# A fused mixer and mixture-of-experts layer on one core: transposes of h and router logits placed elsewhere in the output-projection loop

**Profile.** One profiled execution on the slowest core, in us unless ns is written; L12 is line 12 of the kernel. 1 busy time (PEld: TensorE's weight loads), 2 busy tenths in 40 slices (PEclk: granted clock), 3 DMA queues, 4 the chain that ended last, 5 costly groups with the idle time before them and its releaser, 6 DMA issues.

```text
span 459.0 us, 8982 instructions
## 1 busy us (share of the span) xinstructions
PE 411.0 (90%) x3554; PEld 335.9 (73%) x3554; DVE 232.1 (51%) x528; ACT 191.0 (42%) x284; POOL 164.2 (36%) x109
## 2 busy tenths in 40 slices
PE   7999999999999999999999899996508999869873
PEld 7899999999999899999967566563204656536741
DVE  3579999999999944784475212211200122102014
ACT  4774556758987759446274112130100301201004
POOL 6689888882989985007140000000000000000001
PEclk9999999999999999999999999998957999979998
DMA  8986787853555477958987999999999999999982
GB/s 268 299 240 210 272 273 274 276 182 111 122 199 188 151 274 276 355 196 320 364 328 302 371 427 388 399 421 411 421 422 420 420 422 419 421 419 421 414 320 91
DMA packets 58159, 143.52 MB, mean 313 GB/s; under 512 B 4820, under 2 KB 43740, under 8 KB 46856
## 3 DMA queue, kind: packets, MB, share of 16 engines
q1 hardware_dynamic: 58104, 142.96, 82.2%
q10 hardware_dynamic: 16, 0.00, 0.0%
HBM read 141.91 MB, written 1.05 MB: 311 GB/s over the span
## 4 chain that ended last, share of the span: by engine, by line
PE 60%; SPq 17%; DMA 13%; DVE 4%; issue 3%; ACT 1%; POOLq 0%; DVEq 0%; ACTq 0%
PE ps L1404 15%; PE ps L1402 15%; PE ps L1403 15%; SPq L460 10%; PE ps L1620 6%; DMA ring<-in_w_down 4%; DMA ring<-in_w_up 4%; SPq L478 4%; PE ps L1667 4%; DMA ring<-in_w_gate 3%; SPq L456 3%; DMA ring<-in_w_in 2%; PE ps L1450 2%; PE ps L1596 1%; PE ps L1571 1%
## 5 line engine op out<-in xcount | busy, mean ns | idle before, releaser
L620 POOL TENSOR_TENSOR ring_r<-ring,ring_r 128x1024 fp32r<-128x1024 f32 x58 | 146.8, 2567 | 57.1 <-ACT ring_r L673 57.1
L1402 PE MATMUL ps<-u_hi,ring_r 128*128 128x256 f32 x368 | 104.4, 284 | 1.9 <-issue 1.0
L1404 PE MATMUL ps<-u_hi,ring_r 128*128 128x256 f32 x368 | 104.1, 283 | 0.0
L1403 PE MATMUL ps<-u_lo,ring_r 128*128 128x256 f32 x368 | 103.2, 280 | 0.0
L1001 DVE SCALAR_TENSOR_TENSOR ps<-cpad,par,ps 128x256 f32<-128x256 f32 x232 | 92.0, 476 | 1.1 <-ACT ps L700 1.1
L1620 PE MATMUL ps<-ring,xslot 128*32 128x256 f32 (+1 forms) x704 | 56.9, 423 | 28.5 <-DMA ring<-in_w_gate 17.9
L633 POOL TENSOR_TENSOR hres<-xslot,ring 128x512 f32<-128x512 f32 x1 | 1.3, 1267 | 213.9 <-ACT xslot L907 213.9
L673 ACT ACTIVATE ring_r<-ring 128x2048 fp32r<-128x2048 f32 x35 | 67.1, 1916 | 17.1 <-DMA ring<-in_w_rnn_out 8.9
L1402 PEld LDWEIGHTS ps<-u_hi,ring_r 128*128 128x128 f32 x368 | 69.1, 188 | 2.3 <-issue 2.2
L1403 PEld LDWEIGHTS ps<-u_lo,ring_r 128*128 128x128 f32 x368 | 70.0, 190 | 0.0
L1620 PEld LDWEIGHTS ps<-ring,xslot 128*32 128x32 f32 (+1 forms) x704 | 33.1, 128 | 50.3 <-issue 19.5
(11 more groups left out here) (275 smaller groups left out, 734.2 us busy)
## 6 DMA issues: line engine op xcount, KB each, us to landing
ring<-in_w_up SPq DMA_DIRECT2D x28, 1024.0 KB, 15.0
ring<-in_w_in SPq DMA_DIRECT2D x24, 1024.0 KB, 5.7
ring<-in_w_gate SPq DMA_DIRECT2D x16, 1024.0 KB, 7.9
ring_high<-in_w_down SPq DMA_DIRECT2D x12, 1024.0 KB, 17.8
ring<-in_w_down SPq DMA_DIRECT2D x12, 1024.0 KB, 11.0
ring_high<-in_w_gate SPq DMA_DIRECT2D x8, 1024.0 KB, 14.5
extra<-in_w_gate SPq DMA_DIRECT2D x8, 1024.0 KB, 18.1
ring<-in_w_down SPq DMA_DIRECT2D x16, 512.0 KB, 18.0
```

The costliest lines, as they stand in the source:

```text
L620: gp.tensor_tensor(ring_r[:, MIX_SLOT + k % SEG, cols], ring[:, MIX_SLOT + k % SEG, cols], ring_r[:, HI_SLOT + k % SEG, cols].bitcast(F32) ...
L1402: pe.matmul(dst, w_hi(k), x_hi(k), start=(k == 0), stop=False)
L1403: pe.matmul(dst, w_hi(k), x_lo(k), start=False, stop=False)
L1404: last = pe.matmul(dst, w_lo(k), x_hi(k), start=False, stop=(k == KC - 1))
```

**Old kernel.**

- median of 3 runs: 462.56 us (459.82 to 462.91)
- the profiled execution: 460.72 us, span 459.0 us
- granted PE clock, mean: 0.967 of full speed
- PE busy: 411.0 us (90% of the span)
- DVE, ACT, POOL busy: 232.1, 191.0, 164.2 us
- DMA moved: 143.52 MB, mean 313 GB/s
- DMA from 298 to 436 us, by slices of 11.5 us: 414 to 422 GB/s, nine tenths busy or more

**Computes.**

```python
h = h + mixed @ w_out                       # 256 x 1024, residual stream
u = rms_norm(h, g_ffn)                      # h * rsqrt(mean(h*h) + eps) * g_ffn
g_logits = u @ w_group_router + b_group_router      # 4 columns
e_logits = u @ w_expert_router + b_expert_router    # 32 columns
# group top-1, expert top-2, softmax weights, then for 32 experts:
#   out += combine[:, e] * ((silu(u @ w_gate[e]) * (u @ w_up[e])) @ w_down[e])
```

**Modification.** In the loop over panels, the four transposes of panel p-1 stand between the two token halves of panel p; the last panel's own transposes are done by token half, the first half's between matmuls of the second half's product. Logits of panel p-1 stand behind panel p for p = 1 and 2; those of the last two panels stand behind the last product. The transposes use four PSUM banks in turn in place of two. DVE scales the router weights behind the first half of panel 0, and multiplies by `g_ffn` half by half. ACT takes the root from the sums with scale and bias of its own instruction, and a DVE instruction falls away.

```diff
@@ -403,6 +403,14 @@
 
 
 
+        LAST = SEG - 1
+
+        def hT_ps(c):
+            return ps[:, (0, 1, 6, 7)[c % 4], 0:T]
+
+        def last_hT(tc):
+            return ps[:, 6 + tc, 0:2 * P].rearrange("p (c t) -> p c t", c=2)
+
         def by_stride(row):
             return row.rearrange("p (k a) -> p a k", k=KC)
 
@@ -818,28 +826,31 @@
             weight_hi(K_WOUT + 3)
 
 
-            def squares(p):
-                for tc in range(TC):
-                    act.wait_ge(dve_h, 2 * p + tc + 1)
-                    n = 2 * p + tc
-                    if n >= 3:
-                        act.wait_ge(act_ssq, TC + n - 2)
-                    act.activation(lnw[:, n % 3, :], hres[:, tc, p * PN:(p + 1) * PN], ACT.Square,
-                                   accum_out=ssp[:, tc, p:p + 1]).then_inc(act_ssq, 1)
+            def squares(p, tc):
+                act.wait_ge(dve_h, 2 * p + tc + 1)
+                n = 2 * p + tc
+                if n >= 3:
+                    act.wait_ge(act_ssq, TC + n - 2)
+                act.activation(lnw[:, n % 3, :], hres[:, tc, p * PN:(p + 1) * PN], ACT.Square,
+                               accum_out=ssp[:, tc, p:p + 1]).then_inc(act_ssq, 1)
 
             def take_hT(p):
                 for c in (2 * p, 2 * p + 1):
                     act.wait_ge(pe_hT, c + 1)
-                    act.activation(actT[:, c, :], ps[:, c % 2, 0:T], ACT.Copy).then_inc(act_hT, 1)
+                    act.activation(actT[:, c, :], hT_ps(c), ACT.Copy).then_inc(act_hT, 1)
 
             ready(ACT.Sqrt, 1)
             for p in range(SEG):
-                squares(p)
                 if p:
                     take_hT(p - 1)
+                for tc in range(TC):
+                    squares(p, tc)
+                    if p == LAST:
+                        act.wait_ge(pe_hT, 2 * LAST + tc + 1)
+                        act.activation(actT[:, 2 * LAST:, tc * P:(tc + 1) * P], last_hT(tc), ACT.Copy
+                                       ).then_inc(act_hT, 1)
             act.wait_ge(dve_var, 1)
-            act.activation(stat[:, 4:6], stat[:, 2:4], ACT.Sqrt).then_inc(act_std, 1)
-            take_hT(SEG - 1)
+            act.activation(stat[:, 4:6], stat[:, 0:2], ACT.Sqrt, scale=1.0 / D, bias=stat[:, 21:22]).then_inc(act_std, 1)
             act.wait_ge(dve_rstd2, 1)
             act.wait_ge(dve_hg, 2 * SEG)
             for half in range(2):
@@ -1079,32 +1090,32 @@
                     operand_lo(5 + c, gateA_r[:, c, :], gateA[:, c, :], bufA_r[:, c, 0:T])
                 weight_lo(K_YB + 2 + p)
 
-            def ffn_gain(p):
-                for tc in range(TC):
-                    v.wait_ge(dve_h, 2 * p + tc + 1)
-                    cols = slice(p * PN, (p + 1) * PN)
-                    v.tensor_tensor(by_stride(hg[:, tc, :])[:, cols.start // KC:cols.stop // KC, :],
-                                    hres[:, tc, cols].rearrange("p (a k) -> p a k", k=KC),
-                                    gffn[:, cols].rearrange("p (a k) -> p a k", k=KC), ALU.mult).then_inc(dve_hg, 1)
+            def ffn_gain(p, tc):
+                cols = slice(p * PN, (p + 1) * PN)
+                v.wait_ge(dve_h, 2 * p + tc + 1)
+                v.tensor_tensor(by_stride(hg[:, tc, :])[:, cols.start // KC:cols.stop // KC, :],
+                                hres[:, tc, cols].rearrange("p (a k) -> p a k", k=KC),
+                                gffn[:, cols].rearrange("p (a k) -> p a k", k=KC), ALU.mult).then_inc(dve_hg, 1)
 
             for p in range(SEG):
                 for tc in range(TC):
                     v.wait_ge(pe_wout, 2 * p + tc + 1)
                     hcol = hres[:, tc, p * PN:(p + 1) * PN]
                     v.tensor_tensor(hcol, hcol, ps[:, 4 + tc, 0:PN], ALU.add).then_inc(dve_h, 1)
-                if p == 1:
-                    v.wait_ge(gffn_in, 16)
-                    v.wait_ge(router_in, 64)
-                    for c in range(KC):
-                        v.tensor_scalar(wrt[:, c, :], wrt[:, c, :], par[:, c, R_GFFN:R_GFFN + 1], None, ALU.mult
-                                        ).then_inc(dve_gw, 1)
-                if p >= 1:
-                    ffn_gain(p - 1)
-            ffn_gain(SEG - 1)
+                    if p == tc == 0:
+                        v.wait_ge(router_in, 64)
+                        for c in range(KC):
+                            v.tensor_scalar(wrt[:, c, :], wrt[:, c, :], par[:, c, R_GFFN:R_GFFN + 1], None, ALU.mult
+                                            ).then_inc(dve_gw, 1)
+                    if p == 1 and tc == 0:
+                        v.wait_ge(gffn_in, 16)
+                    if p >= 1:
+                        ffn_gain(p - 1, tc)
+                    if p == LAST:
+                        ffn_gain(p, tc)
 
             v.wait_ge(act_ssq, TC + 2 * SEG)
-            link(v.tensor_reduce(stat[:, 0:2], ssp[:, :, :], AX, ALU.add))
-            v.tensor_scalar(stat[:, 2:4], stat[:, 0:2], 1.0 / D, RMS_EPS, ALU.mult, ALU.add).then_inc(dve_var, 1)
+            v.tensor_reduce(stat[:, 0:2], ssp[:, :, :], AX, ALU.add).then_inc(dve_var, 1)
             v.wait_ge(act_std, 2)
             v.reciprocal(stat[:, 6:8], stat[:, 4:6]).then_inc(dve_rstd2, 1)
             v.wait_ge(dve_rstd2, 1)
@@ -1488,21 +1499,31 @@
 
             def h_transposes(p):
                 for c in (2 * p, 2 * p + 1):
-                    if c >= 2:
-                        pe.wait_ge(act_hT, c - 1)
+                    if c >= 4:
+                        pe.wait_ge(act_hT, c - 3)
                     for tc in range(TC):
                         pe.wait_ge(dve_h, 2 * p + tc + 1)
-                        last = pe.transpose(ps[:, c % 2, tc * P:(tc + 1) * P], hres[:, tc, c * P:(c + 1) * P],
+                        last = pe.transpose(hT_ps(c)[:, tc * P:(tc + 1) * P], hres[:, tc, c * P:(c + 1) * P],
                                             ident[:, :])
                     last.then_inc(pe_hT, 1)
 
-            def logits(p):
-                for c in (2 * p, 2 * p + 1):
-                    pe.wait_ge(act_hT, c + 1)
-                    for tc in range(TC):
-                        last = pe.matmul(ps[:, 2 + tc, 0:NG + NE], actT[:, c, tc * P:(tc + 1) * P], wrt[:, c, :],
-                                         start=(c == 0), stop=(c == KC - 1))
-                return last
+            def last_transposes(tc):
+
+                pe.wait_ge(act_hT, 4)
+                pe.wait_ge(dve_h, 2 * LAST + tc + 1)
+                for j in range(2):
+                    c = 2 * LAST + j
+                    last = pe.transpose(last_hT(tc)[:, j, :], hres[:, tc, c * P:(c + 1) * P], ident[:, :])
+                last.then_inc(pe_hT, 1)
+
+            def logit(c, tc):
+                return pe.matmul(ps[:, 2 + tc, 0:NG + NE], actT[:, c, tc * P:(tc + 1) * P], wrt[:, c, :],
+                                 start=(c == 0), stop=(c == KC - 1))
+
+            def logits(c):
+                pe.wait_ge(act_hT, c + 1)
+                for tc in range(TC):
+                    logit(c, tc)
 
             for p in range(SEG):
                 wait_low(K_WOUT + p)
@@ -1511,20 +1532,31 @@
                     if p:
                         pe.wait_ge(dve_h, 2 * (p - 1) + tc + 1)
                     tok = slice(tc * P, (tc + 1) * P)
+
+                    def before(k):
+                        if p == tc == 0:
+                            pe.wait_ge(dve_split, 4 + 3 + k + 1)
+                        if p == LAST and tc == 1 and k == 2:
+                            last_transposes(0)
+
                     split_products(ps[:, 4 + tc, 0:PN], lambda k: bufA_r[:, k, tok], lambda k: gateA_r[:, k, tok],
-                                   lambda k: w_hi[:, k, :], lambda k: w_lo[:, k, :],
-
-                                   before=(lambda k: pe.wait_ge(dve_split, 4 + 3 + k + 1)) if p == tc == 0 else None
+                                   lambda k: w_hi[:, k, :], lambda k: w_lo[:, k, :], before=before
                                    ).then_inc(pe_wout, 1)
-                if p >= 1:
-                    h_transposes(p - 1)
-                if p == 2:
+                    if p and tc == 0:
+                        h_transposes(p - 1)
+                if p == 1:
                     pe.wait_ge(dve_gw, KC)
-                if p >= 2:
-                    logits(p - 2)
-            h_transposes(SEG - 1)
-            logits(SEG - 2)
-            logits(SEG - 1).then_inc(pe_logit, 1)
+                if 1 <= p < LAST:
+                    logits(2 * p - 2)
+                    logits(2 * p - 1)
+            logits(2 * LAST - 2)
+            last_transposes(1)
+            logits(2 * LAST - 1)
+            for tc in range(TC):
+                pe.wait_ge(act_hT, 2 * LAST + tc + 1)
+                for c in (2 * LAST, 2 * LAST + 1):
+                    last = logit(c, tc)
+            last.then_inc(pe_logit, 1)
 
 
             pe.wait_ge(gp_step, 16)
```

**Predicted.** One chain from the output projection's last product through routing to the first experts was taken to bound the kernel, weights streaming behind; scaling 0.7 us earlier gave 462.56 - 0.7 = 461.9, taken as 461.7 us for run scatter, range 459.2 to 463.6.

**Effect.** Slower: a run takes 1.8% more time than it did.

The changed kernel takes 471.02 us (median of 4 runs, 468.68 to 472.89), the kernel before 462.04 us (4 runs, 459.82 to 462.91). The ratio is 1.0183, with a 95% interval of 1.0149 to 1.0218: slower by 9.0 us. (Ratios in this text are estimated from all runs of both kernels; they are not the quotients of the medians.) The profiled execution took 472.89 us, its span is 470.9 us; PE was busy 416.5 us, DVE 241.4 us (232.1 before), POOL 164.1 us.

A forecast was written before the change was run, and what follows sets the result against it.

The forecast's parts named there:

- the work on PE stays the same: Whole changed section: PE's total work is unchanged; eight logit matmuls and six transposes only move ahead of the last product's end.
- what moves on PE: Output projection: eight logit matmuls (0.82 us) and six transposes (0.66 us) move ahead, so the last add starts 1.48 us later.
- what falls away behind the last add: From the last add to the scaling of the logits: shorter than the 4.26 us before, with scaling at about 234.1 us.
- the sum: Last add 1.48 us later, shorter path behind it: scaling of the logits 0.7 us earlier, 462.56 - 0.7 = 461.9 us.
- The way to a slower kernel that was named: Last product releases two ring units 1.5 us later; without stream slack, 464.0 us; slower by over 1% was given 0.02.
- the idle DMA time before the experts: Weight stream between 245 and 250 us: DMA busy 0.47 of the time, 2.6 us idle, speaking against the slower way.
- the reciprocal end last: Behind the last add: reciprocal at 234.1 us, logits at 233.9 us, so the reciprocal sets the scaling's start.
- the forecast gain: Scaling of the logits starts at about 234.1 in place of 234.81 us, 0.7 us earlier.
- all stages behind move along: Behind the scaling of the logits: every later stage, weight stream included, moves 0.7 us earlier.

**Why the prediction was wrong.**

**The main cause.** DVE scales the router weights in eight small instructions. The change put them between the two adds of the first output panel, beside four POOL instructions that subtract weights in SBUF. Four of the eight each waited until a POOL instruction ended, and the other four came behind POOL's last: 9.60 us for the eight, against 1.27 us with POOL held back. The second add came late, PE stood idle for 5.59 us, and the DMA stream ran dry with it. The kernel before with this one move alone took 471.3 us, the whole change 471.0 us; the changed kernel without the meeting took 461.9 us (POOL held back) and 462.8 us (scaling some 23 us earlier), against 462.3 us of the kernel before. By the Trainium skill, "SBUF — State Buffer", section "Who interferes with whom", VectorE and GpSimd share a pair of SBUF ports as an exclusive lock, which a `tensor_scalar` can take and an instruction with two SBUF inputs contends for with a GpSimd instruction that reads SBUF, and the later of the two blocks until the other is done. These runs agree: 9.60 us beside POOL, 1.27 us without. They show the wait; that the ports are its reason stands on the page alone.

**The step that failed.** The prediction said that the work on PE stays the same, added up what moves on PE and what falls away behind the last add, and took every other move as free. The move of the scaling was in the diff, but in no term of the sum: it was put at nothing, without a reason, and cost PE 7.2 us up to the last add (5.59 idle, and about 1.7 at the low clock behind it). The trace of before had the warning: of the eight scalings the median took 232 ns and the longest 1610 ns, and the longest stood where POOL was at work. Two questions were not asked: what runs on POOL at the new place, and who waits for the instruction behind the scaling. The answer to the second is PE, two matmul halves later.

**The way to a slower kernel that was named** was another: two ring units that the last product releases 1.5 us later. With the scaling moved out of POOL's way they were asked for at 231.9 us, 1.4 us later than before, and the time did not differ from the kernel before by more than the runs resolve (ratio 0.9990, 0.9958 to 1.0021). That delay cost nothing that shows, as the idle DMA time before the experts had suggested.

**The terms that were in the sum came near, with one misread.** They are seen in the changed kernel with the scaling 23 us earlier. Counted from the first add, the last add was forecast 1.48 us later for the work moved ahead of it; it came 1.52 us later ((231.92 - 209.70) against (230.55 - 209.85)). From there to the scaling of the logits 2.1 us were forecast, and 2.34 us measured, against 4.26 before. The forecast let the reciprocal end last, at 2.1 us, and the logits at 1.9 us, with four logit matmuls behind the last two transposes. Twelve stand there, and in the trace of the changed kernel they take 1.28 us; there the reciprocal ended 1.96 us behind the start of the last add, and DVE waited 0.39 us more, for PE's logits. So the logits were scaled 0.55 us earlier, or 0.40 us counted from the first add, where 0.7 was forecast.

**Even so the forecast gain did not reach the experts.** The sum let all stages behind move along, but one hangs on POOL: a DVE subtraction of two columns came 0.55 us earlier, met POOL's low parts of the normed tokens, and took 1.09 us in place of 0.34. The experts' first release of a ring unit was at 248.89 us, against 248.70 us before. With an input of that subtraction taken from PSUM, and the subtraction placed earlier, it took 0.15 us and the release came 0.6 us earlier than in the kernel before, counted from the first add. The whole times, 0.9990 of the kernel before without this edit and 0.9975 with it, have intervals of 0.3 to 0.4% to either side and can't show 0.6 us.

**What stays open.** Of the 9.0 us, the traces of the changed kernel and the kernel before give 7.6 us in the changed section and the routing: 8.74 up to the last add, less 1.91 behind it, plus 0.74 at the subtraction and what waits for it. The other 1.4 us are not shown to come from the scaling. The two profiled runs are further apart than the medians (spans of 470.9 and 459.0 us), because PE's clock was also low elsewhere: at 20 to 24 us (the first add was 1.97 us later) and in the first down projection of the experts (5.35 us in place of 3.65). The second is also in two profiled runs that were not slower than the kernel before. A low clock within the first 24 us is, in these traces, only in the changed kernel and in the kernel before with the scaling alone moved, where it follows 2.8 us in which PE waited for a DMA; whether the scaling has a part in it was not tried.

**What to carry to other kernels.**

When a small instruction is moved to another place in its engine's order, look at what the other engines run at the new place and not only at the gap on its own engine, and ask who waits for the instruction behind it. In a trace, a group of equal instructions whose longest takes many times the median (here 1610 against 232 ns) may be waiting inside its duration, which no idle time shows. Where DVE must work beside POOL, one large instruction paid one wait here, and an operand in PSUM or a place where POOL rests paid none; and a wait of DVE cost time only where another engine waited for what came behind it.

**What the runs showed of the hardware.**

- The wait is paid by instruction, not by data. Eight scalings of 128x36 beside POOL took 9.60 us, four of them with a wait and four at 0.23 us behind POOL's end; one instruction on the same 128x288 took 2.34 us. One DVE instruction got through at each end of a POOL instruction of 2.3 to 3.0 us.
- The engine that had begun lost nothing that shows: POOL's four took 10.00 us beside the four waiting scalings, and 10.12 us before, where one waited. Where larger DVE instructions got through between POOL's, in the kernel with one scaling, POOL's four took 10.58 us.
- DVE's adds with one input from PSUM were not held up beside POOL: 0.41 us in the midst of POOL's work. The subtraction of two columns took 1.09 us with both inputs from SBUF and 0.15 us with one from PSUM.
- An idle time of PE cost more than itself: behind 5.59 us the clock was at 0.50, and the next 12 matmuls and three transposes took about 1.7 us longer than at full clock.
